# The short block of the first layer moves from the fourth place to the third, and products of absent tokens are zeroed instead of being put elsewhere

## The diff under test

The third block (2) becomes the short one of layer one, on all cores: its last 8 tokens are those with which block 3 now begins. In layer two the first core's short block is its last (7) instead of its third (6); the other cores' stays block 6. In the short blocks the copy of the tokens (`xrep`) is scaled by 0 for absent tokens, by an operand `alive` that is loaded at the start, and `dot` writes its products into the ring in every block. With that `accB` is no longer held for products, and the waits that guarded it go. The host's layout of tokens, masks and offsets follows.

```diff
-FIRST_SLOT = [Q0, Q0 + 32, Q0 + 64, Q0 + 96, T - 64, T - 32]
-PARTIAL = (3, 6)
+FIRST_SLOT = [Q0, Q0 + 32, Q0 + 64, FIRST_OWN + Q0 - TB, T - 64, T - 32]
+PARTIAL = (2, 6, 7)
...
-        products = accB[:].rearrange("p a b -> p (a b)")
...
-            for dst, name in ((offsets, "offsets"), (first_core, "first_core"), (others, "others")):
+            for dst, name in ((offsets, "offsets"), (alive, "alive"), (first_core, "first_core"), (others, "others")):
...
-                if kind == "halo" and n == 1:
-                    pe.wait_ge(dot_done, last_gather(PARTIAL[0]))
...
+                if m == PARTIAL[0]:
+                    act.wait_ge(consts_loaded, 160)
                 for quad, cols in zip(QUAD, QCOLS):
-                    last = act.activation(xrep[QUAD[quarter], m % 2, cols], x[quad, m], ACT.Copy)
+                    last = act.activation(xrep[QUAD[quarter], m % 2, cols], x[quad, m], ACT.Copy,
+                                          scale=alive[quad, m:m + 1] if m in PARTIAL else 1.0)
...
-                if m in PARTIAL:
-                    dve.wait_ge(dot_done, s)
-                    if k == 0:
-                        dve.wait_ge(mid_tok_out, 2)
-                        if m > A_BLOCKS:
-                            dve.wait_ge(k_raw_ready, 2)
-                    u_times_x = products
-                else:
-                    u_times_x = u
-                dve.scalar_tensor_tensor(out=u_times_x, in0=u, scalar=1.0, in1=xrep[:, b], op0=ALU.mult, op1=ALU.mult,
+                dve.scalar_tensor_tensor(out=u, in0=u, scalar=1.0, in1=xrep[:, b], op0=ALU.mult, op1=ALU.mult,
                                          accum_out=h[:, b, k:k + 1]).then_inc(dot_done, 1)
...
-        gone = row_slots >= FIRST_OWN - 3 * TB
-        offsets[gone, 3] = DEPTH * NK * NK
-        offsets[gone if first else row_slots < 2 * TB - OWN, 6] = DEPTH * NK * NK
+        alive = np.ones((TB, BLOCKS), np.float32)
+        alive[row_slots >= FIRST_OWN - 3 * TB, 2] = 0.0
+        if first:
+            alive[row_slots >= FIRST_OWN - 3 * TB, 7] = 0.0
+        else:
+            alive[row_slots < 2 * TB - OWN, 6] = 0.0
+        offsets[alive == 0.0] = DEPTH * NK * NK
```

More of the change, by code:

```diff
@@ L272, in trunk @@
         x = sb("x", [P, BLOCKS, W])
-        offsets, first_core, others = sb("offsets", [P, BLOCKS]), sb("first_core", [P, 1]), sb("others", [P, 1])
+        offsets, alive = sb("offsets", [P, BLOCKS]), sb("alive", [P, BLOCKS])
+        first_core, others = sb("first_core", [P, 1]), sb("others", [P, 1])
         first_q, window_q, route_q, offered_x = (sb(n, [P, W]) for n in ("first_q", "window_q", "route_q", "offered_x"))
@@ L1731, in _ @@
             split_low(3)
-            dve.wait_ge(consts_loaded, 144)
+            dve.wait_ge(consts_loaded, 160)
             own.link(dve.tensor_tensor(lam_prod[:], lam_row[:, 0:4:2], lam_row[:, 1:4:2], ALU.mult))
@@ L1817, in lay_out @@
     in_rows = (np.arange(BLOCKS0)[:, None] * TB + row_slots[None]).reshape(-1)
+    block_slots = np.concatenate([np.arange(n, n + TB) for n in FIRST_SLOT])
     column = np.arange(P + AFTER - TB + 24)[None] - P
@@ L1827, in lay_out @@
         mine = {"x_t": tiled(x[0][token].T), }
-        rows = x[0][token[np.concatenate([np.arange(Q0, Q0 + WINDOW), np.arange(T - 2 * TB, T)])[in_rows]]]
+        rows = x[0][token[block_slots[in_rows]]]
         mine["x_slots"] = rows.reshape(BLOCKS0, TB, QUARTERS, W).transpose(2, 1, 0, 3).reshape(P, BLOCKS0, W)
@@ L1834, in lay_out @@
         mine["pad"] = np.where(place >= 0, 0.0, NEG).astype(np.float32)
[L1835 to L1838, removed]
+        key_slots = block_slots[in_rows]
+        query_slots = block_slots.reshape(BLOCKS0, TB)[[0, 1, 3, 2] if first else [0, 1, 4, 5]].reshape(-1)
+        query_slots = query_slots[in_rows[0:4 * TB]]
         slots = np.concatenate([key_slots, query_slots[2 * TB:]])
@@ L1842, in lay_out @@
         known = np.ones(KEYS, bool)
-        known[Q - 2 * TB:WINDOW] = False
+        known[FIRST_OWN - TB:3 * TB] = False
         if first:
-            known[:] = np.arange(KEYS) < FIRST_OWN
+            known[WINDOW:] = False
         known = known[in_rows]
@@ L1856, in lay_out @@
         offsets[:, 4 if first else 6:] = NK * NK
-        gone = row_slots >= FIRST_OWN - 3 * TB
-        offsets[gone, 3] = DEPTH * NK * NK
-        offsets[gone if first else row_slots < 2 * TB - OWN, 6] = DEPTH * NK * NK
-        mine["offsets"] = np.tile(offsets, (QUARTERS, 1))
+        alive = np.ones((TB, BLOCKS), np.float32)
[5 more added lines that the diff above has]
+        offsets[alive == 0.0] = DEPTH * NK * NK
+        mine["offsets"], mine["alive"] = np.tile(offsets, (QUARTERS, 1)), np.tile(alive, (QUARTERS, 1))
         own.append(mine)
@@ L1882 @@
             for core in range(CORES)]
-    first = np.concatenate([rows[0][0:64], rows[0][96:128], rows[0][64:64 + FIRST_OWN - 96]])
+    first = np.concatenate([rows[0][0:64], rows[0][96:96 + FIRST_OWN - 96], rows[0][64:96]])
     return np.concatenate([first] + [each[P - OWN:] for each in rows[1:]]).reshape(1, T, D)
```

## The computation

```python
def peer(x, w_query, sub_keys, u_emb, v_emb):
    ...
    top_s, pos = lax.top_k(cand, K)                       # K = 16
    eidx = jnp.take_along_axis(cidx, pos, axis=-1)
    g = jax.nn.softmax(top_s, axis=-1)
    u = u_emb[eidx]
    hval = jax.nn.gelu(jnp.einsum('thkd,td->thk', u, xb, ...), approximate=False)
    w = (g * hval).astype(xb.dtype)
    return jnp.einsum('thk,thkd->td', w, v_emb[eidx])

for i in range(DEPTH):                                    # DEPTH = 2
    mix = diff_attention(...) if i % N_MIXERS == 0 else swa_attention(...)   # window of 128
    x = layer_norm(DN_ALPHA * x + mix, ln1_g[i], ln1_b[i])
    x = layer_norm(DN_ALPHA * x + peer(x, ...), ln2_g[i], ln2_b[i])
```

## Baseline

| | before |
|---|---|
| time, median of 3 runs (lowest to highest) | 994.27 us (992.4 to 994.67) |
| the profiled execution | 996.38 us; span of its slowest core (core 3) 994.6 us |
| spans of the 8 cores | 977.3 to 994.6 us; the first core 984.2 us |
| granted TensorE clock, core 3 | 0.691 of full speed |
| busy: PE, DVE, ACT, POOL | 57%, 64%, 45%, 30% of the span |
| indirect transfers | 251.68 MB in 256 issues, 75.4% of the 16 engines' span |
| all transfers | 295.30 MB, mean 297 GB/s |
| chain that ended last | DMA 35%, PE 26%, DVE 17%, ACT 11%, issue 8% |

### Its profile

How to read it: one execution, slowest core, us unless ns; L and a number is a source line. 1 busy time by engine, 2 the same in 40 slices (tenths; PEclk the granted TensorE clock), 3 DMA queues, 4 the chain that set the end, 5 groups by cost and what they waited for, 6 DMA issues and landing times.

```text
span 994.6 us, 15392 instructions; the slowest of 8 cores (977.3 to 994.6 us)
## 1 busy us (share of the span) xinstructions
PE 567.0 (57%) x5546; PEld 283.9 (29%) x5546; DVE 639.4 (64%) x1740; ACT 448.7 (45%) x1121; POOL 297.9 (30%) x263
## 2 busy tenths in 40 slices
PE   8999983664555455425555643673558357633333
PEld 7788851221221121202322300330223023300000
DVE  3675227766875876555765579667775898696334
ACT  3775335555663555544333443453343455552122
POOL 0000002343443332422132353433243334434430
PEclk9999996595776575757666855685656657855555
DMA  8566535999999999999999799999999998899995
GB/s 223 180 198 195 181 121 157 341 342 334 327 337 341 339 327 342 300 321 335 319 331 331 250 286 344 337 342 334 331 333 326 331 344 294 278 308 330 339 342 203
DMA packets 49772, 295.30 MB, mean 297 GB/s; under 512 B 8216, under 2 KB 9760, under 8 KB 18720
## 3 DMA queue, kind: packets, MB, share of 16 engines
q0 software_dynamic: 36864, 251.68, 75.4%
q1 hardware_dynamic: 12832, 42.63, 13.8%
HBM read 310.54 MB, written 0.52 MB: 313 GB/s over the span
## 4 chain that ended last, share of the span: by engine, by line
DMA 35%; PE 26%; DVE 17%; ACT 11%; issue 8%; another core or an unknown queue 1%; POOL 1%; SPq 0%; POOLq 0%; DVEq 0%; ACTq 0%
DMA ring<-in_pk_uv,ew_eidx 33%; PE accA L835 7%; DVE ring L1512 5%; PE cb L715 2%; DMA da_w<-in_da_w 2%; ACT ew_gelu L1242 2%; ACT ew_xrep L1232 2%; DVE accB L1512 1%; PE cb L978 1%; PE cb L993 1%; ACT ew_diag L1246 1%; ACT L1242 1%; POOL ring L574 1%; PE accA L612 1%
## 5 line engine op out<-in xcount | busy, mean ns | idle before, releaser
L574 POOL DMA_INDIRECT ring<-in_pk_uv,ew_eidx x256 | 297.1, 1161 | 674.2 <-PE accA L835 456.6
L835 PE MATMUL accA<-ring,ew_diag 128*32 128x256 f32 x2048 | 236.6, 554 | 343.1 <-ACT ew_diag L1246 340.3
L1512 DVE SCALAR_TENSOR_TENSOR ring<-ring,ew_xrep 128x1024 f32<-128x1024 f32 x192 | 232.8, 1224 | 155.3 <-DMA ring<-in_pk_uv,ew_eidx 154.0
L1242 ACT ACTIVATE ew_gelu<-sel,ew_h 128x32 f32<-128x32 f32 x256 | 81.8, 320 | 329.4 <-DVE ring L1512 247.0
L835 PEld LDWEIGHTS accA<-ring,ew_diag 128*32 128x32 f32 x2048 | 54.2, 131 | 495.5 <-ACT ew_diag L1246 443.2
L1512 DVE SCALAR_TENSOR_TENSOR accB<-ring,ew_xrep 128x1024 f32<-128x1024 f32 x64 | 78.8, 1232 | 39.4 <-DMA ring<-in_pk_uv,ew_eidx 37.2
L1246 ACT ACTIVATE ew_diag<-ew_gelu,ew_gates 128x32 f32<-128x32 f32 x256 | 82.3, 322 | 9.2
L1232 ACT ACTIVATE ew_xrep<-ew_x 32x256 f32<-32x256 f32 x128 | 52.9, 414 | 3.5 <-DVE ew_x L1649 1.8
L1520 DVE TENSOR_TENSOR da_whl<-da_w,da_whl 128x1024 fp32r<-128x1024 f32 x24 | 29.3, 1222 | 25.3 <-ACT da_whl L1070 25.1
L1242 ACT ACT_TABLE_LOAD x32 | 41.1, 1283 | 0.6
L1070 ACT ACTIVATE da_whl<-da_w 128x1024 fp32r<-128x1024 f32 x24 | 25.5, 1062 | 25.3 <-DMA da_w<-in_da_w 24.8
(11 more groups left out here) (255 smaller groups left out, 1029.9 us busy)
## 6 DMA issues: line engine op xcount, KB each, us to landing
da_w<-in_da_w SPq DMA_DIRECT2D x24, 512.0 KB, 4.9
ew_sw_w<-in_sw_w SPq DMA_DIRECT2D x8, 640.0 KB
da_wo<-in_da_w_o SPq DMA_DIRECT2D x8, 512.0 KB, 6.2
ring<-in_pk_uv,ew_eidx POOLq DMA_INDIRECT x256
ew_wo<-in_sw_w_o SPq DMA_DIRECT2D x8, 512.0 KB
ew_wq<-in_pk_wq SPq DMA_DIRECT2D x8, 512.0 KB
ew_wq<-in_pk_wq SPq DMA_DIRECT2D x1, 3072.0 KB, 12.3
da_x_stage<-in_x_t SPq DMA_DIRECT2D x4, 512.0 KB, 10.2
```

The lines of the kernel that those rows point to most:

```text
L574: pool.indirect_dma_start(out=ring[s % RING], out_offset=None, in_=a["pk_uv"], in_offset=bass.IndirectOffsetOnAxis(ap=eidx[:, m % 2, k:k + ...
L835: pe.matmul(accA[quad, m % 2, 0:W], diag[:, s % 4], ring[s % RING][:, D:][:, cols], start=(k == 0), stop=(k == STEPS - 1)).then_inc(pv_don ...
L1242: act.activation(spread[:, s % 4], sel[:], ACT.Gelu, scale=h[:, m % 2, at]).then_inc(gelu_done, 1)
L1512: dve.scalar_tensor_tensor(out=u_times_x, in0=u, scalar=1.0, in1=xrep[:, b], op0=ALU.mult, op1=ALU.mult, accum_out=h[:, b, k:k + 1]).then_ ...
```

## A guess before measuring

The prediction took transfers to bound the kernel where the change acts. Minus 6 us in the fourth block plus 3 us lost in the third made 3 us less: 991 us, 984 to 997, with 0.56 for faster by over 0.2%.

## On the chip

Change in run time: +0.84%.

| | before | after |
|---|---|---|
| time, median of 5 runs each (lowest to highest) | 994.27 us (991.01 to 995.56) | 1004.24 us (1001.55 to 1018.42) |
| ratio | 1 | 1.0084, 95% interval 1.0055 to 1.0114: 8.4 us slower |
| the profiled execution | 996.38 us | 1018.42 us |
| span of core 3 | 994.6 us | 1002.6 us |
| indirect transfers | 251.68 MB in 256 issues | 251.68 MB in 256 issues |

In the profiled execution of the changed kernel, as in some executions of the experiments, one die was granted a lower clock than the other; executions that it clearly slowed don't count in the ratios, its page is that of a core so slowed (core 5, 1016.6 us), and so what follows is read on core 3, on the other die, or as the median of eight cores.

What follows compares the result with a forecast made beforehand.

Steps and rivals of the forecast that it cites:

- What the third block gives back: Steps 64-95: a short block is worth 25 us where transfers limit; 9 us in its first 12 steps, 15 in its last 20.
- the first 12 steps: Third block, at 400-450 us: 9 us to give, 1.5 us already idle; attention and table loads take over, 3 us lost.
- The last 20 steps of the third block give back their full 15 us: Third block, transfers 0.97 to 1.00 busy, only 9 steps at 450-500 us: the saving of 15 us comes in full.
- single wait of 27.44 us for the ring: At 450-500 us, where layer two's weights come as well: single waits for the ring this long, read as transfers limiting.
- The fourth block fills 6 us of idle time: Steps 96-127, 500-600 us: full transfers hide layer-two work on TensorE and fill most of 8 us idle, minus 6 us.
- The sum: Whole kernel: minus 6 us in the fourth block plus 3 us lost in the third, so 3 us less.
- The strongest way to the other side: Third block: attention and routing cannot be squeezed, half of 25 us stays idle; fourth pays 25 less 8: 999 us.
- Bytes, waits and products: Bytes stay the same; the waits on accB cost nearly nothing; 1.233 us for a product is that of the ring.
- The first core: Layer two: its short last block helps a core that isn't the slowest, 984.2 against 994.6 us.

## Review

### Why the prediction was wrong

The kernel became 8.4 us slower (5.5 to 11.3), where 3 us less were forecast. The main cause: the short block, whose rowless tokens save 25 us of transfers, was moved into a stretch in which attention, mixing and table loads stand at fixed steps and need nearly as long as the full transfers took. Transfer engines that had been busy idled there instead: in the first 20 of the third block's 32 steps (steps 64 to 84) 11.3 us instead of 1.4, as the median of eight cores. With part of that fixed work taken out, four table loads and 48 of 64 mixing matmuls, the changed kernel took 8.0 us less (give or take 4.4), and the kernel before only 1.7 us less (give or take 3.4).

**What the third block gives back.** This step failed. The forecast read transfers that are nearly always busy as transfers that will speed up nearly in full when their bytes fall: of 24 us it put 3 as lost, all in the first 12 steps. That transfers bound the stretch before was right, at a DMA share of 0.95 to 1.00. But such a share tells that transfers are the limit, not by how much: the next limit stood right behind. In the first 12 steps idle time rose by 6.7 us (from 1.1 to 7.9), not 3. On one core the next limit can be read from the waits: GpSimd, which issues the transfers, waited 7.1 us for TensorE behind 64 matmuls of 5.3 us (its longest wait for it there was 6.2 us before), and table loads took 10.3 of 44 us. In the trace of before the same work stood in the chain of waits from 377 to 417 us, with no wait for a transfer into the ring in it; that was given 3 us. The first 12 steps ran at 371 to 409 us on core 3, mostly ahead of the window of 400 to 450 us from which their idle time had been read.

**The last 20 steps of the third block give back their full 15 us.** Right for the middle, wrong at both ends. Steps 84 to 94 idled for 0.0 us. But steps 76 to 84 still belonged to the first gap (4.1 us idle instead of 0.1), and at 94 to 96 idle time went from 0.3 to 2.9 us. There the work with which layer two begins stops all issues for some 22 us, in every kernel, and six short transfers run out. With the rows of absent tokens left out in steps 80 to 89 alone this idle time was 0.1 us, with 80 to 95 it was 2.2. What the forecast took for a single wait of 27.44 us for the ring was the way of one transfer from its issue to its landing. VectorE waited for the ring at most 4.4 us at a time (before, core 3, 340 to 560 us: total, times, longest):

```profile
DVE ring L1512 <- DMA ring<-in_pk_uv,ew_eidx: 41.7, 22, 4.4
```

**The fourth block fills 6 us of idle time.** Right in its mechanism, mis-sized: 2.4 us as the median of the cores (from 3.3 to 0.9). The 8 us of idle time had been read on core 3, the slowest in that execution, and core 3 was the exception: 7 us of it lay in one window of 50 us.

**The sum.** Forecast: minus 6 plus 3. Measured by idle time: minus 2.4 plus 9.9 (steps 64 to 84) plus 2.6 (94 to 96), or 10 us more, against 8.4 us by the clock. The strongest way to the other side had been named, that the engines can't be squeezed in the third block; its price of 999 us was still below the 1002.7 us that the ratio gives.

**Bytes, waits and products.** Right that the bytes stay, 251.68 MB in both. That the freed waits on PSUM and the product's place cost nearly nothing is borne out as far as the runs go: with the products in place and the short blocks left, the ratio was 1.0023 (0.9982 to 1.0063), and steps 64 to 128 kept their length. That the copies of tokens by an operand take 505 instead of 414 ns was not in the sum. The Trainium skill, page "ScalarE: Activation LUTs", section "What ACT_TABLE_LOAD costs", puts some 93 ns on each pointer operand of an activation; the trace agrees, with 91 ns. It comes to 4.4 us of ScalarE's time over 48 copies, of which 16 stand in the third block.

**The first core.** Right that it doesn't matter: its last 31 steps took 70.7 instead of 92.9 us, but it ended at 981.1 us, ahead of the others.

**What stays open.** Fetching the absent tokens' rows after all made the changed kernel 14.7 us slower and the kernel before 18.8 us, and the two kernels so made differ by 4.3 us, though the 64 steps of their third and fourth blocks take the same 243 us. Noise, or a small cost of the in-place products elsewhere, weren't told apart. Nor was it told apart how much of the lost relief is owed to the table loads and how much to the mixing.

### What to carry to other kernels

A share of busy time near 1 names the limit and not its margin. Before bytes are taken from a stretch, add up what each other engine must do in it, in its fixed order and with its table loads, and compare that with the time the transfers would then take; the saving ends at the larger. Where a ring of few buffers must bridge a stop of the issuing engine (here six buffers and 22 us), smaller transfers bridge less of it: save bytes away from such a stop. And read a margin on several cores, as the slowest one may be so for just that margin.

### What the runs showed of the hardware

A change of ScalarE's tables cost its load alone. Core 3, after:

```profile
401.70 0.68 ACT L1094 ACTIVATE da_E<-cb,da_nmax 128x512 f32<-128x512 f32 x1
402.27 0.20 ACT L1094 ACTIVATION_READ_ACCUMULATOR da_E<-cb,da_nmax 128x1 f32 x1
402.49 1.28 ACT L1243 ACT_TABLE_LOAD   x1
...
403.78 0.32 ACT L1243 ACTIVATE ew_gelu<-sel,ew_h 128x32 f32<-128x32 f32 x1
```

The load starts 0.02 us after the work before it and gelu 0.01 us behind it, so the switch is 1.3 us. Of this core's 68 loads, 67 start at most 0.02 us after the work before them. The Trainium skill, page "ScalarE: Activation LUTs", section "What ACT_TABLE_LOAD costs", gives 1283 ns for the load, with which the trace agrees, and another 1380 ns of drain for every switch to a different set, 2.66 us together; here no such drain is to be seen, and the measurement decides.

The transfers kept their rate with a quarter of their rows left out. Over steps 84 to 94, where they hardly idled in either kernel, the eight cores moved 327 to 334 GB/s while busy with short transfers after, and 325 to 338 GB/s with full ones before. What fell was only the time of each.
